# Eight load slots given out by a plan instead of in turn

### What is the reference?

```python
cs = jax.nn.silu(c)
mod = cs @ w_ada[layer] + b_ada[layer]                      # 2048 x 12288
sh1, sc1, g1, sh2, sc2, g2 = jnp.split(mod, 6, axis=-1)
h = rms_norm(x, norm1_g[layer]) * (1 + sc1[:, None]) + sh1[:, None]
proj = h @ w_in[layer]                                      # q, k, v of two groups of heads
...
mix = jnp.concatenate([na_o, da_o], axis=-1) @ w_out[layer]
x = x + g1[:, None] * mix
h2 = rms_norm(x, norm2_g[layer]) * (1 + sc2[:, None]) + sh2[:, None]
ff = (jax.nn.silu(h2 @ w_gate[layer]) * (h2 @ w_up[layer])) @ w_down[layer]
x = x + g2[:, None] * ff
return rms_norm(x, final_g)
```

### What was edited?

The slot of each load is taken from a table that is made when the program is built. `ring_plan` walks through the stream, gives each load the slot that by its count comes free first, and counts a slot as free again `hold` positions later: one for an ada block, three to five for a weight unit. A load waits for the last load in its own slot, and the counts of the semaphores follow the table. The order of the loads, their sizes and the number of slots stay.

```diff
+def hold(kind, n):
+
+    if kind == "ada":
+        return 1
+    return 5 if 2 * n < H_Q else 4 if H_VDA <= 2 * n < H_KNA else 3
+
+
+def ring_plan():
+
+    free, last = [i - RING for i in range(RING)], [None] * RING
+    slots, before, loads = [], [], []
+    for pos, (kind, n) in enumerate(STREAM):
+        slot = min(range(RING), key=lambda i: free[i])
+        slots.append(slot)
+        before.append(last[slot])
+        loads.append(slots.count(slot))
+        free[slot], last[slot] = pos + hold(kind, n), pos
+    return slots, before, loads
+
+
+SLOT, BEFORE, LOADS = ring_plan()
...
         def slot_of(pos):
-            return (pos % RING) * UNIT
+            return SLOT[pos] * UNIT
...
         def landed(eng, pos):
-            eng.wait_ge(raw_in[pos % RING], 16 * (pos // RING + 1))
+            eng.wait_ge(raw_in[SLOT[pos]], 16 * LOADS[pos])
...
-                if pos >= RING:
-                    before, m = STREAM[pos - RING]
+                if BEFORE[pos] is not None:
+                    before, m = STREAM[BEFORE[pos]]
...
-                sp.dma_start(raw[:, slot_of(pos):slot_of(pos) + UNIT], src).then_inc(raw_in[pos % RING], 16)
+                sp.dma_start(raw[:, slot_of(pos):slot_of(pos) + UNIT], src).then_inc(raw_in[SLOT[pos]], 16)
```

### Where does the old version spend its time?

The page is one execution under the profiler, slowest core; times in us unless marked ns, Lnnn a source line. Parts: engine busy times, 40 slices in busy tenths (PEclk is TensorE's granted clock), DMA queues, the critical chain, the costliest instruction groups (busy, mean ns, idle before and its releaser), DMA issues.

```text
span 963.2 us, 8779 instructions; the slowest of 8 cores (952.7 to 963.2 us)
## 1 busy us (share of the span) xinstructions
PE 763.7 (79%) x3234; PEld 552.5 (57%) x3234; DVE 762.5 (79%) x844; ACT 464.0 (48%) x536; POOL 43.4 (5%) x35
## 2 busy tenths in 40 slices
PE   6578777889697877986898589888878778768876
PEld 2356556667576677864666465655555455445544
DVE  1799898878787586776789999888878888877886
ACT  4121212771111122332268468676667677666664
POOL 0000001000000029000002100000000000000000
PEclk9799898899998898999799889999999999999998
DMA  9989999999999999999979999999999999999993
GB/s 290 346 279 310 333 328 313 341 341 346 329 339 342 334 338 339 342 333 344 334 258 317 341 331 343 343 347 328 344 347 338 330 344 344 341 334 341 342 333 123
DMA packets 44460, 314.70 MB, mean 327 GB/s; under 512 B 4897, under 2 KB 5169, under 8 KB 6785
## 3 DMA queue, kind: packets, MB, share of 16 engines
q1 hardware_dynamic: 43634, 311.14, 95.8%
q0 software_dynamic: 784, 3.01, 1.0%
HBM read 313.61 MB, written 0.52 MB: 326 GB/s over the span
## 4 chain that ended last, share of the span: by engine, by line
DMA 45%; PE 31%; DVE 14%; ACT 5%; issue 3%; SPq 1%; POOL 1%; DVEq 0%; ACTq 0%
DMA raw<-in_w_gu 16%; DMA raw<-in_w_in 15%; DMA raw<-in_w_down 10%; DVE w_lo L907 7%; PE PS L372 5%; DMA raw<-in_w_ada 4%; PE PS L373 3%; ACT w_hi L676 3%; DVE raw L914 3%; PE PS L439 2%; PE PS L440 2%; PE PS L441 2%; PE PS L392 2%; PE PS L401 1%; PE PS L402 1%
## 5 line engine op out<-in xcount | busy, mean ns | idle before, releaser
L676 ACT ACTIVATE w_hi<-raw 128x1024 fp32r<-128x1024 f32 x391 | 395.1, 1051 | 388.5 <-DMA raw<-in_w_in 272.5
L907 DVE TENSOR_TENSOR w_lo<-raw,w_hi 128x1024 fp32r<-128x1024 f32 x391 | 463.8, 1225 | 123.0 <-ACT w_hi L676 122.0
L914 DVE CUSTOM_DVE_ANT_0 raw<-raw,cs 128x2048 f32<-128x2048 f32 x96 | 220.1, 2308 | 21.5 <-DMA raw<-in_w_ada 21.1
L372 PE MATMUL PS<-w_hi,h 128*128 128x512 f32 x352 | 157.1, 446 | 56.3 <-DVE w_lo L907 55.9
L373 PE MATMUL PS<-w_lo,h 128*128 128x512 f32 x352 | 140.9, 400 | 0.0
L372 PEld LDWEIGHTS PS<-w_hi,h 128*128 128x128 f32 x352 | 67.4, 192 | 120.3 <-DVE w_lo L907 80.8
L372 PE MATMUL PS<-w_hi,f_parts 128*128 128x512 f32 x176 | 78.5, 446 | 29.1 <-DVE w_lo L907 28.9
L401 PE MATMUL PS<-Hs,w_hi 128*128 128x512 f32 x128 | 55.4, 433 | 31.8 <-DVE w_lo L907 31.7
L373 PEld LDWEIGHTS PS<-w_lo,h 128*128 128x128 f32 x352 | 67.9, 193 | 8.8
L439 PE MATMUL PS<-w_hi,Hs 128*128 128x512 f32 x128 | 55.0, 430 | 21.1 <-DVE w_lo L907 21.1
L373 PE MATMUL PS<-w_lo,f_parts 128*128 128x512 f32 x176 | 70.7, 402 | 0.0
(11 more groups left out here) (161 smaller groups left out, 878.3 us busy)
## 6 DMA issues: line engine op xcount, KB each, us to landing
raw<-in_w_ada SPq DMA_DIRECT2D x96, 1024.0 KB, 17.3
raw<-in_w_gu SPq DMA_DIRECT2D x88, 1024.0 KB, 19.5
raw<-in_w_in SPq DMA_DIRECT2D x48, 1024.0 KB, 16.9
raw<-in_w_down SPq DMA_DIRECT2D x42, 1024.0 KB, 19.9
raw<-in_w_out SPq DMA_DIRECT2D x16, 1024.0 KB, 7.5
xh<-in_x SPq DMA_DIRECT2D x4, 1024.0 KB, 10.7
late<-in_bias_da POOLq DMA_DIRECT2D x1, 2048.0 KB, 24.3
raw<-in_w_down SPq DMA_DIRECT2D x3, 512.0 KB, 17.8
```

The lines of the kernel that those rows point to most:

```text
L372: pe.matmul(bank(b), stationary(k), hi, start=k == 0, stop=False)
L676: act.activation(w_hi[:, hi_half(n)], raw[:, raw_half(n)], ACT.Copy).then_inc(hi_made, 1)
L907: dve.tensor_tensor(w_lo[:, raw_half(n)], raw[:, raw_half(n)], w_hi[:, hi_half(n)].bitcast(F32), ALU.subtract)\
L914: dve.tensor_tensor_reduce(raw[:, a:a + UNIT], raw[:, a:a + UNIT], cs[:, :], 1.0, 0.0, ALU.mult, ALU.add, modp[:, b:b + 1]).then_inc(ada_d ...
```

### How fast was the old version?

| what | value |
| --- | --- |
| median of three runs | 974.53 us (965.07 to 981.55) |
| profiled execution | 965.0 us; span of its slowest core 963.2 us |
| PE, DVE, ACT, POOL busy | 79%, 79%, 48%, 5% |
| DMA | 314.70 MB, mean 327 GB/s |
| issue to landing of an ada block, a w_in unit, a w_gu unit | 17.3, 16.9, 19.5 us |

### What was expected?

The prediction took loads to bound most of the kernel, with VectorE limiting the gain in the key projection: 7 of 11.8 us lost come back, 974.5 - 7 = 967.5 us. It stated 967 us, 956 to 977 in 8 of 10 cases.

### What happened to the run time?

The kernel now needs 0.52% less time.

The changed kernel takes 960.14 us (median of 14 runs, 958.61 to 970.02) against 967.0 us for the kernel before in 14 runs; the ratio is 0.9948, with a 95% interval of 0.9926 to 0.9971. That is a gain of 0.0052 x 967.0 = 5.0 us (2.8 to 7.2). In some runs the cores of one die show a lower clock and the time is longer; the ratio leaves these slow runs out and the two medians hold them, so it differs from 960.14 / 967.0 = 0.993. The profiled execution took 958.61 us, and its slowest core spans 956.8 us.

What follows compares the result with a forecast made beforehand.

Steps and rivals of the forecast that it cites:

- The mechanism: Key projection: load queue waits for weight units while blocks' slots are free; giving those slots first removes most waits.
- the eight waits: Key projection, 48 to 168 us: load queue waits 105.5 us for TensorE to finish with weight units; queue drains between bursts.
- The lost loading, 11.8 us: Key projection, 48 to 168 us: rates below the 347 GB/s of the stretch before lose 11.8 us of loading.
- VectorE as the limit, 7 of 11.8 us: Key projection: VectorE, busy 108.8 of 120 us, limits the gain; about 7 of 11.8 us come back.
- Kept to the end: Behind the key projection the engines load at full rate, so the early gain, about 7 us, is kept.
- No loss at attention: Around attention, a late block holding back a load was only the way to slower, about 981 us; over 2% slower: 0.03.
- way to slower: Around attention, a late block holds back a load: 3.4 us in two places, no early gain, about 981 us.
- The dip near 500 us: Attention holds up weights in a full ring, 229 GB/s from 490 to 500 us; claimed to stay.
- The predicted time: Whole kernel: 974.5 us less 7 gives 967.5 us; within 2% of before: 0.91.

### Why was the prediction right, and where its sum was not?

**The mechanism: right.** The prediction said that in the key projection the load queue, which issues in order, stands before the slot of a weight unit that TensorE has not released while the slots of the blocks of the conditioning matrix behind it are free, that the DMA engines drain meanwhile, and that the plan, which gives each load the slot that by its count comes free first, ends this. That is the main cause of the measured gain of 5.0 us (967.0 us, ratio 0.9948). With the plan in the key projection alone the kernel took 0.9944 of the time before; with the plan everywhere but there it took 0.9990. In the changed kernel loading from 48 to 168 us rises from 322.8 to 341.0 GB/s as the mean of eight cores, and TensorE starts the next stage, the query projection, at 161.4 instead of 166.7 us.

What the single waits cost was put too simply: the prediction let the queue drain behind each of the eight waits and had the plan take most of them away. On core 1 the waits for the key projection's weight units fell from 105.5 to 22.5 us, but those for blocks rose from 0.9 to 87.7, and the sum from 106.4 to 116.9. The engines run dry where a wait nearly outlasts the loads in flight, those issued and not yet landed. One load of 2048 x 128 x 4 bytes at 341 GB/s takes 1.05 MB / 341 GB/s = 3.1 us, so the five to seven loads in flight when a wait began last about 15 to 22 us by this estimate, and the waits reached 17.0. Before, 13 of 59 waits on the eight cores left at most one load in flight, and the lowest rate over 3 us around them was 141 GB/s in the mean; around the other 46 it was 271. In the changed kernel every wait of 2 us or more left at least three in flight, and the rate was 324. A plan that counts a weight unit free after three positions instead of five still waited 78.0 us for weight units on core 1, in eight waits of at most 11.7 us; on all cores three waits left one load in flight, and the kernel lost nothing in time (0.9938).

The Trainium skill's page "Perfetto Trace Analysis" (section Optimization Strategy) says that the same gap repeating on the engine that should be saturated can mean too little SBUF for the next tile. Here a long wait of the load queue did repeat with each weight unit (eight times), but it went with the same eight slots, only used in another order.

**The lost loading, 11.8 us: mis-sized.** The prediction added up 11.8 us of loading lost from 48 to 168 us. It read this from core 1, the slowest core of that execution, against its own best stretch of 347 GB/s. Two things are wrong with that. Core 1 was the worst of the eight: the two rows below are cores 0 and 1 of the kernel before from 48 to 168 us (length; busy us of PE, PEld, DVE, ACT, POOL; clock, DMA share, GB/s), and the other six lie between 320 and 327 GB/s.

```profile
48.00:168.00 120.00, 96.73 (x366) 74.78 (x365) 111.26 (x133) 27.25 (x36) 2.87 (x2) 0.90 0.99 327
...
48.00:168.00 120.00, 93.70 (x366) 72.85 (x364) 108.79 (x130) 25.91 (x33) 2.88 (x2) 0.92 0.96 313
```

And 347 is not a rate that lasts: with the queue never dry all eight cores run at 340 to 342. The loss that can be won back is (341.0 - 322.8) x 120 / 341 = 6.4 us as the mean of the cores. The Trainium skill's page "DMA: Bandwidth & Descriptors" (section Specifications) gives about 358 GB/s as the limit of HBM for one core; the 341 held here is 95% of that.

**VectorE as the limit, 7 of 11.8 us: wrong.** The prediction let only about 7 us come back because VectorE was busy 108.8 of 120 us. With VectorE's sums over the conditioning blocks halved in this stage (half of each sum left out), it was busy 87.8 us instead of 116.3, and the next stage started at 160.9 instead of 161.4 us. The loads ran at 341.8 GB/s against 341.0, with the DMA engines busy throughout. So a VectorE 97% busy was not what limited; the loads were. That the 7 us came out near the measured 5.0 was luck: a loss counted nearly twice too large was cut by a limit that was not there.

**Kept to the end: nearly right.** The prediction let what is gained early be kept to the end. The trace gives the first and last start of the query projection's products; on core 1, before and after:

```profile
L372 PE MATMUL PS<-w_hi,h_own x64: 389/398/794, 168.7 to 216.2; 128*128 128x512 f32 x64
```

```profile
L395 PE MATMUL PS<-w_hi,h_own x64: 387/398/795, 164.2 to 212.0; 128*128 128x512 f32 x64
```

The start of the query projection moved by 166.7 - 161.4 = 5.3 us, of attention by 452.9 - 448.5 = 4.4, of the gate and up projections by 552.1 - 547.0 = 5.1, of the down projection by 813.8 - 809.6 = 4.2, all as means of the cores. A little may be given back at once: from 168 to 300 us the cores load at 338.1 GB/s against 340.5 before, and 2.4 x 132 / 341 = 0.9 us. So 6.4 - 0.9 leaves 5.5 us, beside 5.0 measured. This is one execution of each kernel; with a weight unit counted free after three positions instead of five the rate there was 340.9, and why it differs was not measured.

**No loss at attention: right.** The prediction's way to slower was a block around attention that is worked off late and holds up a load whose old slot was free. With the plan everywhere but in the key projection the ratio was 0.9990 (0.9968 to 1.0013), and the way from the query projection to attention stayed at 286 us. The dip near 500 us stayed as well: 248 GB/s on core 1 from 490 to 500 us against 229.

**The predicted time.** The predicted 967.5 us was 974.5 us less 7; measured were 960.14, which is 7.4 below it. Three runs had given 974.53 us for the kernel before, 14 runs give 967.0: the starting point was 7.5 us too high. From there the measured ratio gives 962.0, where 7 us less would be 960.0, and the two medians lie 6.9 us apart, inside the interval of the ratio (2.8 to 7.2 us).

### What carries over to other kernels?

Where one in-order queue fills a ring with tiles of different holding times, use by turn makes the queue stand before the slot of a tile held long while other slots are free; giving out the slot that comes free first cost no memory and no instruction here (eight slots and 8779 instructions on the page before and after), and the counted holding times needn't be exact (a weight unit counted free after three positions gave 0.9938, after five 0.9948). Look for it as a few long waits on one releaser and almost none on the other, with the DMA engines dry between bursts. The sum of the waits does not tell, as it even rose here (106.4 to 116.9 us) while the loss went away; the loads still in flight when a wait ends do. Size the gain by the rate that the cores hold when the queue never drains, as the mean of all cores and not from the slowest.

### What did the runs show that was not expected?

The cores of a pair do not start alike. Over the first 48 us of the profiled executions the kernel before loads at 290 and 319 GB/s on cores 0 and 1, 291 and 318 on 2 and 3, 291 and 319 on 4 and 5, 292 and 318 on 6 and 7; in the changed kernel's execution it is 315 and 289, 288 and 316, 289 and 316, 293 and 311. Which core of a pair is ahead differs between executions: core 1 had 319 before and 289 after. The cause stays open.

```profile
0.00:48.00 48.00, 30.56 (x60) 15.01 (x61) 20.60 (x32) 16.40 (x13) 2.29 (x13) 0.89 0.96 319
```

```profile
0.00:48.00 48.00, 28.28 (x54) 13.60 (x55) 19.00 (x30) 16.41 (x13) 2.29 (x13) 0.86 0.94 289
```

That is (319 - 289) x 48 / 341 = 4.2 us of loading, nearly as much as the whole change moves. So one core compared with itself in two executions cannot show a gain of this size, and the mean over the cores can: it is 304.8 GB/s before and 302.1 after in these 48 us.
